# Hyena's long convolutions as token-tile sums and transforms by frequency residue modulo 8

### What is the reference?

```python
def bidir_long_conv(z, h_fwd, h_bwd, d_skip):
    n = z.shape[1]
    taps = jnp.concatenate([h_fwd, jnp.zeros_like(h_fwd[:1]), h_bwd[:0:-1]], axis=0)
    taps = taps * lax.rsqrt(jnp.sum(taps * taps, axis=0, keepdims=True) + EPS)
    zf = jnp.fft.rfft(z.astype(jnp.float32), n=2 * n, axis=1)
    tf = jnp.fft.rfft(taps, n=2 * n, axis=0)
    y = jnp.fft.irfft(zf * tf[None], n=2 * n, axis=1)[:, :n]
    return (y + z.astype(jnp.float32) * d_skip.astype(jnp.float32)).astype(z.dtype)
...
    z = parts[0]
    for o in range(HYENA_ORDER):
        z = parts[o + 1] * bidir_long_conv(z, filt[:, o, 0], filt[:, o, 1], d_skip[o])
    return z
```

### Which lines change?

The 1024-point transform is taken by frequency residue modulo 8. VectorE first forms sums and differences of the token tiles (`token_sums`); each group of residues then needs a transform of one 128-token tile only: one block with the frequencies 8j and 8j+4, and the blocks 8j+1, 8j+2 and 8j+3, whose partners come by symmetry. The inverse runs each block by itself, and VectorE combines the blocks into the four token tiles. The 512-point transform takes the even blocks of it. Channels go in two halves of 256. The products read PSUM directly, on VectorE, and GpSimd adds them. The skip weights are added to the filters' spectra in `scale_spectrum`, in the filters' stage, and the multiply-adds of the skip term are gone from `inverse`. The smaller matrices are made on the host side as constants. Blank lines, removed bodies and the hunks that only rename a tile are left out below.

```diff
@@ -1360,8 +1360,7 @@
             for src, dst, half, b, free, full, _ in halves:
                 c = half + k * 128 * x.st
                 pe.wait_ge(*free)
-                acc(PS[:, b, :], [(dftc[:, t, c:c + 128 * x.st:x.st], src[:, t, :]) for t in range(x.nt)]
-                    ).then_inc(*mm.up())
+                acc(PS[:, b, :], [(dftc[:, t, c:c + 128], src[:, t, :]) for t in range(x.nt)]).then_inc(*mm.up())
             pe.wait_ge(*squared)
             for c in range(4):
                 m = pe.matmul(PS[:, x.bn, c:c + 1], u[:, c * 128:c * 128 + 128], ones[:, 0:1],
...
@@ -1421,7 +1420,8 @@
             a.wait_ge(*x.scaled[k][1])
             a.dma_start(spectra[x.o, :, x.at + 2 * k + 1], x.Ti[:, k, :]).then_inc(*ld_spill.up())
-    def scale_spectrum(x):
+    def scale_spectrum(x, skip, loaded):
         b = bank()
         free, full, copied = psum_free[b], mm.next(), ac.next()
...
@@ -1445,13 +1445,25 @@
         def dve():
             v.wait_ge(*copied)
+            v.wait_ge(*loaded)
             for k in range(x.nt):
-                v.tensor_tensor(x.Tr[:, k, :], x.Tr[:, k, :], scl, ALU.mult).then_inc(*vl.event())
+                v.tensor_tensor(x.Tr[:, k, :], x.Tr[:, k, :], scl, ALU.mult).then_inc(*vl.step())
+                v.wait_ge(*vl.at)
+                v.scalar_tensor_tensor(x.Tr[:, k, :], skip, 4.0 / x.nt, x.Tr[:, k, :], ALU.mult, ALU.add).then_inc(
+                    *vl.event())
         def pool():
             g.wait_ge(*copied)
+            g.wait_ge(*loaded)
             for k in range(x.nt):
-                g.tensor_tensor(x.Ti[:, k, :], x.Ti[:, k, :], scl, ALU.mult).then_inc(*gl.event())
+                if k:
+                    g.tensor_tensor(x.Ti[:, k, :], x.Ti[:, k, :], scl, ALU.mult).then_inc(*gl.event())
+                    continue
+                g.tensor_tensor(x.Ti[:, k, :], x.Ti[:, k, :], scl, ALU.mult).then_inc(*gl.step())
+                for i in range(4 // x.nt):
+                    g.wait_ge(*gl.at)
+                    add = g.tensor_tensor(x.Ti[0:1, 0, :], x.Ti[0:1, 0, :], skip[0:1, :], ALU.add)
+                    add.then_inc(*(gl.event() if i == 4 // x.nt - 1 else gl.step()))
         tensor()
         act()
         dve()
...
@@ -1503,8 +1516,11 @@
         if k == 0:
             tap_norm(long0)
         t4 = [tap(1, ZR, ZI, 0, 2 * k + 1, 2 * k + 1)]
+        if k == 0:
+            g.wait_ge(*t4[0])
+            g.dma_start(dec[0], bcast(D["hy_skip"][0], 0, 128)).then_inc(*ld_skip[0].up())
         ada_step(0, 4 + k)
-    scale_spectrum(long0)
+    scale_spectrum(long0, dec[0], ld_skip[0].all())
     long1 = spectrum(1, 4, 0, ZR, ZI, *T01[1][0:2])
     for k in range(4):
         strip(long1, k, t4 if k == 0 else [])
...
@@ -1515,7 +1531,7 @@
             t2 = [tap(1, zr, zi, 512, 4 + k, k)]
         if k == 2:
             store_spectrum(long0)
-            scale_spectrum(short0)
+            scale_spectrum(short0, dec[0], ld_skip[0].all())
         ada_step(0, 6 + k)
         if k == 2:
             t_mod = modulation(0)
...
@@ -1526,6 +1542,9 @@
             store_spectrum(short0)
             tap_norm(long1)
         ada_step(0, 10 + k)
+    skip1 = sb(BIG + 18432, 512)
+    g.wait_ge(*mm.last())
+    g.dma_start(skip1, bcast(D["hy_skip"][1], 0, 128)).then_inc(*ld_skip[1].up())
     for e in (pe, v, a, g):
         e.wait_ge(*ld_const.all())
     ada_fold()
...
@@ -1542,8 +1561,8 @@
     modulated(0, hT, X, grid(BIG + 27648, 3, 512), [tn], t_mod)
     t_turned, t_hT = mm.last(), dv.last()
     tap_norm(short1)
-    scale_spectrum(long1)
-    scale_spectrum(short1)
+    scale_spectrum(long1, skip1, ld_skip[1].all())
+    scale_spectrum(short1, skip1, ld_skip[1].all())
     store_spectrum(long1)
     store_spectrum(short1)
     g.wait_ge(*t_turned)
...
@@ -1674,11 +1693,12 @@
     ada_fold()
     t_mod1 = modulation(1)
     f = barrier()
-    dftf, dftg = sb(HL, 4, 1024), sb(HL + 4096, 8, 512)
+    fwd, inv = sb(HL, 11, 128), sb(HL + 1408, 13, 128)
     for tok in f:
         g.wait_ge(*tok)
-    g.dma_start(dftf, D["dftf"].rearrange("(k p) n -> p k n", p=128)).then_inc(*ld_dft.up())
-    g.dma_start(dftg, D["dftg"].rearrange("(k p) n -> p k n", p=128)).then_inc(*ld_dft.up())
+    g.dma_start(fwd[:, 0:8, :], D["dftf"][0:128, :].rearrange("p (b n) -> p b n", b=8)).then_inc(*ld_dft.up())
+    g.dma_start(fwd[:, 8:11, :], D["dftx"].rearrange("p (b n) -> p b n", b=3)).then_inc(*ld_dft.up())
+    g.dma_start(inv, D["dfti"].rearrange("p (b n) -> p b n", b=13)).then_inc(*ld_dft.up())
     qT = sb(BIG, 4, 768)
     kp = sb(BIG + 3072, 768)
     zeros = sb(BIG + 5888, 256)
...
@@ -1711,14 +1731,14 @@
     tr, ti = sb(BIG + 4096, 2, 512), sb(BIG + 5120, 2, 512)
     TR1, TI1 = sb(XR, 4, 512), sb(XR + 2048, 4, 512)
     tr1, ti1 = sb(XR + 4096, 2, 512), sb(XR + 5120, 2, 512)
-    ZR, ZI = sb(BIG + 21504, 4, 512), sb(BIG + 23552, 4, 512)
-    zr, zi = sb(BIG + 25600, 2, 512), sb(BIG + 26624, 2, 512)
-    tmpa, tmpb = sb(BIG + 27648, 512), sb(BIG + 28160, 512)
-    sc3, sc4 = sb(BIG + 28672, 512), sb(BIG + 29184, 512)
-    dsk = grid(BIG + 29696, 2, 512)
-    products, z_ready = {}, [(), ()]
+    ZP = [grid(BIG + 21504 + h * 2048, 4, 512) for h in range(2)]
+    zp = [grid(BIG + 25600 + h * 1024, 2, 512) for h in range(2)]
+    ring = [grid(BIG + 27648 + i * 1024, 2, 512) for i in range(2)]
+    back1, back2, sums = grid(BIG + 29696, 3, 512)
+    cross = part2[:, 0:256]
+    ring_read, back_read = [], {"first": None, "second": None}
+    c8 = math.sqrt(0.5)
     ld_T = [[Loads(nc, f"spectrum{o}_{k}") for k in range(5)] for o in range(2)]
-    ld_skip = Loads(nc, "skip_loaded")
     for o in range(2):
         for k in range(4):
             a.dma_start((TR, TR1)[o][:, k, :], spectra[o, :, 2 * k]).then_inc(*ld_T[o][k].up())
...
@@ -1726,135 +1746,219 @@
         for k in range(2):
             a.dma_start((tr, tr1)[o][:, k, :], spectra[o, :, 8 + 2 * k]).then_inc(*ld_T[o][4].up())
             a.dma_start((ti, ti1)[o][:, k, :], spectra[o, :, 9 + 2 * k]).then_inc(*ld_T[o][4].up())
...
+    class Half:
+        def __init__(self, t0, nt, h, T, loads, y):
+            self.t0, self.nt, self.h, self.T, self.loads, self.y = t0, nt, h, T, loads, y
+            self.long = nt == 4
+            self.P = (ZP if self.long else zp)[h]
+            self.order = (0, 2, 1, 3) if self.long else (0, 1)
+            self.ready = {}
+        def tiles(self, t0, t1, part=0):
+            c = part * 512 + self.h * 256
+            return UC[:, self.t0 + t0:self.t0 + t1, c:c + 256]
+    def token_sums(u):
+        y = u.y
+        if u.long:
+            u.ready = {2: dv.next(), 0: dv.next(), 1: dv.next(), 3: dv.next()}
+            y0, y4, y1r, y1i, y2r, y2i, y3r, y3i = [y[:, i, :] for i in range(8)]
+            z = [u.tiles(t, t + 1)[:, 0, :] for t in range(4)]
+            v.wait_ge(*vl.at)
+            v.tensor_tensor(y[:, 2:4, :], u.tiles(0, 2), u.tiles(2, 4), ALU.add).then_inc(*vl.step())
+            v.tensor_tensor(y[:, 4:6, :], u.tiles(0, 2), u.tiles(2, 4), ALU.subtract).then_inc(*vl.event())
+            v.wait_ge(*vl.at)
+            v.tensor_tensor(y0, y1r, y1i, ALU.add).then_inc(*vl.step())
+            v.tensor_tensor(y4, y1r, y1i, ALU.subtract).then_inc(*vl.event())
+            v.scalar_tensor_tensor(y3i, y1i, -c8, z[2], ALU.mult, ALU.add).then_inc(*vl.step())
+            v.wait_ge(*vl.at)
+            v.scalar_tensor_tensor(y1i, y1i, -c8, z[2], ALU.mult, ALU.subtract).then_inc(*vl.step())
+            v.scalar_tensor_tensor(y1r, y2i, c8, z[0], ALU.mult, ALU.add).then_inc(*vl.event())
+            v.scalar_tensor_tensor(y3r, y2i, -c8, z[0], ALU.mult, ALU.add).then_inc(*vl.event())
+        else:
+            u.ready = {0: dv.next()}
+            z = [u.tiles(t, t + 1)[:, 0, :] for t in range(2)]
+            v.wait_ge(*vl.at)
+            v.tensor_tensor(y[:, 0, :], z[0], z[1], ALU.add).then_inc(*vl.step())
+            v.tensor_tensor(y[:, 1, :], z[0], z[1], ALU.subtract).then_inc(*vl.event())
+            u.ready[1] = u.ready[0]
+    def forward(u):
         work = []
...
+        for k in u.order:
+            b = bank()
+            i = len(ring_read) % 2
+            work.append((k, b, psum_free[b], mm.next(), i, ring_read[-2] if len(ring_read) > 1 else [], dv.next(),
+                         gp.next(), None if k else ac.next()))
+            psum_free[b] = work[-1][6]
+            ring_read.append([work[-1][7]] if k else [work[-1][7], work[-1][8]])
+        u.products = {x[0]: x[8] or x[7] for x in work}
+        def tensor():
+            pe.wait_ge(*ld_dft.all())
+            for k, b, free, full, _, _, _, _, _ in work:
+                re, im = PS[:, b, 0:256], PS[:, b, 256:512]
+                pe.wait_ge(*free)
+                pe.wait_ge(*u.ready[k])
+                if k == 0:
+                    for dst, at in ((0, 0), (256, 4)):
+                        for p, i in ((0, 0), (64, 1)):
```

(201 more changed lines are left out.)

### What does the profiler show before the change?

How to read it: one execution, slowest core, us unless ns; L and a number is a source line. 1 busy time by engine, 2 the same in 40 slices (tenths; PEclk the granted TensorE clock), 3 DMA queues, 4 the chain that set the end, 5 groups by cost and what they waited for, 6 DMA issues and landing times.

```text
span 3351.0 us, 42600 instructions
## 1 busy us (share of the span) xinstructions
PE 3059.5 (91%) x17068; PEld 2371.2 (71%) x17068; DVE 1625.3 (49%) x3071; ACT 1046.1 (31%) x1839; POOL 464.2 (14%) x375
## 2 busy tenths in 40 slices
PE   6979998999798889899999889998899999889999
PEld 2458784448797448566688679888647688768988
DVE  5454666552367763564424542334473524553344
ACT  2233335200323541353322332221263422332231
POOL 3220003122001441121111000000040202000000
PEclk9989998999899999899999899999999999989999
DMA  4343221202323214211322132322301223122222
GB/s 159 101 130 101 92 85 51 82 0 72 103 64 96 51 44 96 66 40 32 95 94 95 63 107 94 88 88 77 85 9 62 64 94 109 55 88 88 88 89 76
DMA packets 248212, 266.08 MB, mean 79 GB/s; under 512 B 12794, under 2 KB 227946, under 8 KB 247953
## 3 DMA queue, kind: packets, MB, share of 16 engines
q1 hardware_dynamic: 228336, 206.03, 20.3%
q0 software_dynamic: 11120, 40.94, 3.6%
q10 hardware_dynamic: 8560, 16.38, 1.9%
HBM read 249.18 MB, written 13.11 MB: 78 GB/s over the span
## 4 chain that ended last, share of the span: by engine, by line
PE 58%; DVE 10%; issue 2%; ACT 2%; DMA 1%; POOL 0%; DVEq 0%; SPq 0%; ACTq 0%; POOLq 0%
PE PS L343 32%; PE PS L3321 10%; PE PS L155 4%; PE PS L1062 2%; PE PS L1049 2%; PE PS L3235 2%; PE PS L1073 2%; DVE S L1100 2%; DVE HL L292 1%; DVE S L1128 1%; DVE S L2247 1%; DVE S L1121 1%; ACT HL L285 1%; DVE S L2243 1%; PE PS L2997 1%
## 5 line engine op out<-in xcount | busy, mean ns | idle before, releaser
L343 PE MATMUL PS<-xT,HL 128*128 128x512 f32 (+1 forms) x3408 | 799.7, 396 | 18.8 <-DVE xT L2146 12.0
L343 PEld LDWEIGHTS PS<-xT,HL 128*128 128x128 f32 (+1 forms) x3408 | 642.9, 189 | 169.7 <-DVE xT L2146 13.7
L292 DVE TENSOR_TENSOR HL<-S,HL 128x2048 fp32r<-128x2048 f32 (+1 forms) x198 | 409.4, 2073 | 715.4 <-ACT HL L285 713.5
L285 ACT ACTIVATE HL<-S 128x2048 fp32r<-128x2048 f32 (+1 forms) x198 | 339.9, 1723 | 720.0 <-PE PS L3321 278.0
L3321 PE MATMUL PS<-HL,hd 128*128 128x256 f32 x3072 | 376.0, 286 | 11.3 <-DVE hd L3312 11.2
L3321 PEld LDWEIGHTS PS<-HL,hd 128*128 128x128 f32 x3072 | 374.5, 194 | 13.4 <-DVE hd L3312 12.9
L1159 ACT ACTIVATE S<-S,S 128x256 f32<-128x256 f32 (+5 forms) x292 | 189.2, 648 | 208.8 <-DVE S L1100 201.6
L1194 POOL TENSOR_SCALAR S<-S,S 128x512 f32<-128x512 f32 (+4 forms) x104 | 178.8, 1719 | 404.1 <-DVE S L1115 234.4
L155 PE MATMUL PS<-S,S 128*128 128x256 f32 (+2 forms) x960 | 220.5, 390 | 11.3 <-DVE xT L2146 9.3
L1062 PEld LDWEIGHTS PS<-S,S 128*128 128x128 f32 (+1 forms) x1048 | 114.5, 141 | 145.9 <-issue 38.3
L1062 PE MATMUL PS<-S,S 128*128 128x128 f32 (+1 forms) x1048 | 171.4, 290 | 43.8 <-DVE S L1128 15.6
(11 more groups left out here) (372 smaller groups left out, 3882.1 us busy)
## 6 DMA issues: line engine op xcount, KB each, us to landing
S<-in_mlp_w_up SPq DMA_DIRECT2D x32, 1024.0 KB, 5.4
S<-in_mlp_w_down SPq DMA_DIRECT2D x32, 1024.0 KB, 5.0
S<-in_w_in SPq DMA_DIRECT2D x28, 1024.0 KB, 5.2
S<-in_w_ada SPq DMA_DIRECT2D x24, 1024.0 KB, 5.2
S<-in_w_gate SPq DMA_DIRECT2D x24, 1024.0 KB, 5.1
S<-in_w_in SPq DMA_DIRECT2D x36, 512.0 KB, 5.1
S<-in_w_mix_out SPq DMA_DIRECT2D x8, 1024.0 KB, 5.1
spectra<-S ACTq DMA_DIRECT2D x24, 256.0 KB, 3.4
```

The lines of the kernel that those rows point to most:

```text
L285: m = a.activation(high, raw, ACT.Copy)
L292: m = v.tensor_tensor(low, raw, high.bitcast(F32), ALU.subtract)
L343: m = pe.matmul(dst, l[x], r[y], start=(i == 0 and j == 0), stop=(i == n - 1 and j == 2))
```

### How long did it take before?

| what | before |
|---|---|
| median of 3 runs | 3349.03 us (3346.52 to 3353.23) |
| the profiled execution's own time | 3352.88 us |
| its span | 3351.0 us |
| TensorE busy (PE) | 3059.5 us, 91% |
| weight loads (PEld) | 2371.2 us, 71% |
| VectorE busy (DVE) | 1625.3 us, 49% |
| ScalarE busy (ACT) | 1046.1 us, 31% |
| GpSimd busy (POOL) | 464.2 us, 14% |
| mean granted clock of TensorE | 0.963 |

### What happened to the run time?

Faster: a run takes 1.2% less time than it did.

The changed kernel takes 3306.72 us (median of 4 runs, 3301.98 to 3311.78) against 3349.31 us before: ratio 0.9875, 95% interval 0.986 to 0.989, 42.6 us or 1.3% faster. The profiled execution took 3301.98 us.

What follows compares the result with a forecast made beforehand. TensorE was taken to bound the Hyena stage: 83 us of work plus 3, 3 and 5 gives 94 instead of 142, 48 saved; less 6 for the scalings, net 42, perhaps a little more: 3306 us, range 3288 to 3326.

Steps and rivals of the forecast that it cites:

- TensorE's work: Hyena stage: 192 calls of 256 columns replace 160 of 512, so TensorE's work falls from 138 to 83 us.
- Head, drain and handovers: Hyena stage, added to TensorE's work: 3 us for first token sums, 3 for the drain, 5 for handovers and GpSimd beside VectorE.
- VectorE beside TensorE: Hyena stage: VectorE's products, token sums and combining take some 81 us, almost TensorE's share, but four halves overlap.
- The scalings in the filters' stage: Filters' stage: the skip path's added operations cost some 4 us at the last scaling and 2 at the earlier ones.
- The strongest way to end slower: Handovers between four engines break TensorE's run, its clock falls: 83 us become 166, kernel about 3375 us; chance of slower 0.03.

### Why was the prediction right, and where its steps missed?

**The cause.** Forecast were 3306 us and 43 us saved; measured were 3306.72 us and 42.6 us. The cause is fewer multiplies on the engine that set the Hyena stage. The new transforms need 192 calls of 256 columns in place of 160 of 512, 40% fewer columns. TensorE's back-to-back run went from 137.6 to 80.3 us, and the stage, from the last multiply of the attention to the gate's first, from 142.67 to 88.25 us. With the new transforms alone the kernel was 52.4 us faster (3295.91 us against 3348.29), with the skip weights added to the filters' spectra alone, on the old transforms, it was 0.25% slower (3355.01 us), and with each of the new multiplies issued twice the kernel took 73.7 us more than the change. That the total came within 1 us is in part luck. The forecast was 48 us from the stage less 6 for the scalings of the spectra. In the profiled executions it was 54.4 less 8.2, which is 46.3 us at the gate (the first work behind the stage), and some 4 us of them are missing in the medians.

**TensorE's work: right, slightly too high.** The step counted 192 calls of 256 columns at 0.433 us each, 83 us. Measured were 80.3 us. The 160 full-width calls took 71.7 us busy, 0.45 us each, a little more than the step's price. The other 32 have 64 output columns and go in pairs to the two halves of the output partitions: four of them took 1.02 us where four full calls took 1.8.

```profile
638.86 1.08 PE L1814 MATMUL PS<-S 128*64 128x256 f32 x8
639.88 5.45 PE L155 MATMUL PS<-S 128*128 128x256 f32 x24
```

**Head, drain and handovers: 11 us counted, 8 measured.** The step added 3 us for VectorE's token sums ahead of the first multiply (2.83 measured), 3 for the drain, from the last multiply to the gate (5.18 measured), and 5 for handovers. No gap stands between TensorE's first and last multiply of the stage; each of its waits is at an end. The stage was forecast at 94 us and took 88.25: 6 us more saved.

**VectorE beside TensorE: close, and closer than the sum said.** The step put VectorE at 81 us and trusted the overlap. VectorE was busy for 74.3 us. But with half of the terms left out of the multiplies, TensorE's busy time fell to 54.3 us and the stage stayed at 88.9 us: the chain of VectorE with its waits for ScalarE and GpSimd (some 11 us in both kernels) takes as long as the whole stage. The step set VectorE's busy time, not this chain, beside TensorE's work; that cost nothing only because both came out about as long. TensorE and VectorE have become about equal limits. Less of TensorE's work did not shorten the stage, and more of it lengthened it by nearly all of what was added. Less of VectorE's work was not tested; as TensorE runs without a gap, it could win no more than the 8 us at the ends.

**The scalings in the filters' stage: too low.** The skip weights are now added to the filters' spectra, by 12 more VectorE operations and six one-row additions on GpSimd. The step put 4 us on the last scaling and 2 on the two before. Measured from ScalarE's copy of the scale factors to TensorE's next work behind the scaling, the last one cost 2.7 us (3.5 for the scaling; 0.8 came back, as ScalarE's next rounding of weights began 7.9 us behind its copy of the scale factors instead of 8.7) and the two before 6.1 (2.8 and 3.4). The 2 us had no working behind them, and that was the step's miss. It looked for the path on VectorE, which holds for the last scaling: there ScalarE's second copy waited for VectorE's addition. At the first two scalings TensorE waits for GpSimd's squares, and GpSimd had become later twice: its added one-row additions took 1.6 us each, nearly as much as a full tile, and at the first scaling VectorE's additions ran beside its squares and stretched them: the first three took 1.48, 1.37 and 1.59 us, against 1.03, 1.05 and 1.26 with those additions left out. From the first scaling to TensorE's work behind the last the changed kernel took 126.17 us, the kernel before 117.67. Leaving out the one-row additions took 6.1 us off, leaving out VectorE's 6.4, and the new transforms with the old scaling 9.9. Beside GpSimd a VectorE multiply of 128x512 took 1.75 us instead of 0.69, and a GpSimd multiply that began 0.05 us behind one of VectorE's took 1.77. The Trainium skill says, in "SBUF — State Buffer", section "SBUF: two separate sides", that VectorE's operations with two SBUF inputs and GpSimd's take turns on a shared pair of ports, the other waiting for the whole instruction. The trace agrees, and in the Hyena stage VectorE's products, with one input in PSUM, kept 0.68 us with GpSimd running beside them.

**The strongest way to end slower** was that handovers break TensorE's run and its clock falls. The 3375 us given for it were too low by the prediction's own terms: 83 us more on 3306 are 3389. Inside the stage the clock fell only at the head: after 2.83 us without work the granted clock was 0.50 from 631 to 633 us and 0.74 from 633 to 635, and 1.00 again from 635. The first 8 small records took 1.98 us instead of 1.08 and the next 24 5.97 instead of 5.45, 1.4 us in all. The danger was real: with half of the terms left out TensorE had waits of 3.7 and 4.5 us inside the stage, and from 667 to 674 us and from 677 to 683 us, behind them, its mean granted clock was 0.76 and 0.72.

**What is left.** At the gate the profiled execution was 46.3 us ahead, at the end 50.9, while the medians differ by 42.6. From the gate on the program is the same, yet it took between 2583.6 and 2593.2 us in the traces of the eight kernels. Those few us are not explained by the change, and their cause stays open.

### What carries over to other kernels?

Where one engine runs back to back, less work on it shortens the stage by about as much, until the next engine's chain is as long; add up the chain with its waits, not its busy time alone. Here VectorE's 74 us of work made a chain of 89. Small additions moved into another stage are priced by whom they delay: a one-row operation on GpSimd cost nearly as much as a full tile, and TensorE was waiting behind it.

### What was not expected of the hardware?

- GpSimd's addition of 1x512 took 1.59 us beside VectorE, its multiply of 128x512 1.77 us. With VectorE's additions left out, one addition of 1x512 ran with VectorE idle and took 1.25 us, and the multiply of 128x512 behind it 1.25 too: the rows hardly counted.

```profile
233.98 1.25 POOL L1462 TENSOR_TENSOR S<-S 1x512 f32<-1x512 f32 x1
235.20 1.25 POOL L1457 TENSOR_TENSOR S<-S 128x512 f32<-128x512 f32 x1
```

- Four float32 calls with 64 output columns, each pair on different halves of the output partitions, took 1.02 us against 1.8 us for four calls with 128. The Trainium skill, in "TensorE: Matmul & The Clock Gate", section "Why this matters for your kernels", advises placing outputs of fewer than 128 columns so that each lands in a column group of its own; the trace agrees with a factor of 1.8 for two.
- A wait of 2.83 us on TensorE was followed by a granted clock of 0.50, the lower of its two levels, from 631 to 633 us, and 0.74 over the next 2 us, while a wait of 0.61 us at the same place before was not: the granted clock of that stage was 1.00. The same at the gate: its 24 records took 4.23 us after a wait of 5.18 us, at a mean granted clock of 0.64, and 2.81 us at 1.00 after a wait of 0.83 us, with the multiplies issued twice.
